# Decoder block on eight cores: PSUM banks of the attention stage dealt out anew, and two weight loads moved in the queue

**Profiler page.** One profiled execution on the slowest core, in us unless ns is written; L12 is line 12 of the kernel. 1 busy time (PEld: TensorE's weight loads), 2 busy tenths in 40 slices (PEclk: granted clock), 3 DMA queues, 4 the chain that ended last, 5 costly groups with the idle time before them and its releaser, 6 DMA issues.

```text
span 2746.4 us, 53087 instructions; the slowest of 8 cores (2721.5 to 2746.4 us)
## 1 busy us (share of the span) xinstructions
PE 2530.6 (92%) x20544; PEld 1862.4 (68%) x20544; DVE 1206.7 (44%) x2723; ACT 799.7 (29%) x1519; POOL 102.9 (4%) x197
## 2 busy tenths in 40 slices
PE   1358999997999999997999999999999999999999
PEld 1236566575677777784666667966666666678888
DVE  2332556557555555553112114555555555531111
ACT  3322645544222222232110113543333333310000
POOL 0000000000000000000000000000000000000000
PEclk9999999999999999998999999999999999999999
DMA  8986324242344444436446457364445444466652
GB/s 199 220 145 108 56 58 93 44 100 47 75 98 102 98 103 94 94 91 149 88 88 111 90 93 174 127 144 82 90 86 103 79 81 92 82 126 135 136 125 76
DMA packets 70985, 287.04 MB, mean 105 GB/s; under 512 B 7378, under 2 KB 33362, under 8 KB 44114
## 3 DMA queue, kind: packets, MB, share of 16 engines
q0 software_dynamic: 27792, 195.08, 39.9%
q1 hardware_dynamic: 42948, 88.56, 10.1%
HBM read 457.71 MB, written 20.97 MB: 174 GB/s over the span
## 4 chain that ended last, share of the span: by engine, by line
PE 87%; DMA 7%; DVE 3%; issue 2%; ACT 1%; SPq 0%; DVEq 0%; POOL 0%; ACTq 0%; POOLq 0%
PE ps L568 36%; PE ps L781 12%; PE ps L923 11%; PE ps L881 4%; PE ps L677 4%; PE ps L787 4%; PE ps L681 4%; DMA A<-xw 3%; DMA slab<-w_ada 2%; PE ps L635 2%; PE ps L790 2%; PE ps L622 1%; PE ps L685 1%; PE ps L582 1%; DMA slab<-w_in 1%
## 5 line engine op out<-in xcount | busy, mean ns | idle before, releaser
L568 PE MATMUL ps<-hT,slab 128*128 128x343 bf16 (+2 forms) x6432 | 944.1, 309 | 14.6 <-DMA slab<-w_ret_br 11.3
L568 PEld LDWEIGHTS ps<-hT,slab 128*128 128x128 bf16 x6432 | 624.0, 97 | 329.9 <-issue 15.2
L781 PE MATMUL ps<-slab,hT 128*128 128x256 bf16 x3072 | 361.3, 273 | 0.1
L781 PEld LDWEIGHTS ps<-slab,hT 128*128 128x128 bf16 x3072 | 297.5, 98 | 36.9 <-issue 1.8
L923 PE MATMUL ps<-slab,A 128*128 128x256 bf16 x2816 | 307.6, 273 | 0.0
L923 PEld LDWEIGHTS ps<-slab,A 128*128 128x128 bf16 x2816 | 275.5, 98 | 31.9
L1142 ACT ACTIVATE hT<-ps,A 128x341 f32<-128x341 f32 (+1 forms) x264 | 167.6, 637 | 414.4 <-PE ps L568 348.1
L1550 DVE SCALAR_TENSOR_TENSOR hT<-ps,A,hT 128x341 f32<-128x341 f32 (+1 forms) x264 | 151.2, 573 | 234.3 <-ACT hT L1142 234.3
L977 ACT ACTIVATE A<-ps,C 128x384 bf16<-128x384 f32 (+3 forms) x264 | 137.7, 528 | 138.6 <-PE ps L622 130.0
L1553 DVE SCALAR_TENSOR_TENSOR hT<-ps,A,hT 128x341 f32<-128x341 f32 (+1 forms) x264 | 151.3, 573 | 28.2 <-DVE hT L1550 0.9
L1071 ACT ACTIVATE A<-ps 128x342 f32<-128x342 f32 x96 | 43.6, 456 | 333.8 <-PE ps L568 332.1
(11 more groups left out here) (170 smaller groups left out, 2505.5 us busy)
## 6 DMA issues: line engine op xcount, KB each, us to landing
slab<-w_ada POOLq DMA_DIRECT2D x48, 1024.0 KB, 14.4
slab<-w_in POOLq DMA_DIRECT2D x44, 1024.0 KB, 9.3
slab<-w_up POOLq DMA_DIRECT2D x44, 1024.0 KB, 8.2
A<-xw SPq DMA_DIRECT2D x16, 1024.0 KB, 16.4
A<-rot SPq DMA_DIRECT2D x32, 512.0 KB, 4.9
slab<-w_down POOLq DMA_DIRECT2D x16, 1024.0 KB, 9.6
A<-rot SPq DMA_DIRECT2D x24, 342.0 KB, 3.5
slab<-w_kq POOLq DMA_DIRECT2D x8, 1024.0 KB, 9.0
```

What stands on the lines that cost most here:

```text
L568: i = t.matmul(out, sl[:, kc, m * 128:(m + 1) * 128], rhs(kc), start=kc == 0, stop=kc == nk - 1)
L781: ins = t.matmul(p[:, u * 256:(u + 1) * 256], h_tile(2 * g + u + (8 if what == "g" else 0), kc), sl[:, kc, :], start=kc == 0, stop=kc == N ...
```

**Old kernel.**

| | before |
|---|---|
| time, median of 3 runs | 2856.39 us (2753.2 to 2920.67) |
| profiled execution, its own time | 2747.91 us |
| its span (slowest of 8 cores) | 2746.4 us (others from 2721.5) |
| PE busy | 2530.6 us, 92% |
| VectorE busy | 1206.7 us, 44% |
| ScalarE busy | 799.7 us, 29% |

**Computes.**

```python
h = rms_norm(x, norm1_g) * (1 + scale1) + shift1
qa, ka, va, qr, kr, vr, gr, ga_logit, gb_logit = split(h @ w_in)
qa = rms_norm(heads(qa), q_norm_g); ka = rms_norm(heads(ka), k_norm_g)
ya = moba_attention(qa, ka, heads(va), rel_bias) @ w_attn_br   # top 3 past blocks of 256 keys + own block
yr = retention(rotary(qr), rotary(kr) * d ** -0.5, vr)
yr = (head_group_norm(yr) * silu(gr)) @ w_ret_br
x = x + gate1 * ((sigmoid(ga_logit) * ya + sigmoid(gb_logit) * yr) @ w_o)
h2 = rms_norm(x, norm2_g) * (1 + scale2) + shift2
val, gt = split(causal_depthwise_conv(h2 @ w_up))
return x + gate2 * ((silu(gt) * val) @ w_down)      # shift, scale, gate come from silu(c) @ w_ada
```

**Modification.** The block sums rotate over banks 2, 6 and 7 where it was 6 and 7; the projections of the pairs, and those of the first retention head, rotate over banks 0 and 1 where it was 0, 1 and 2. The later retention heads keep three banks. The loads of w_o's slabs 0 and 1, which wait for the store of the last head's z, stand in the queue ahead of the second slab of w_ret_br where they stood ahead of the first.

```diff
-                            p_o = claim("O", z, nb, bank=6 + n_o % 2)
+                            p_o = claim("O", z, nb, bank=(2, 6, 7)[n_o % 3])
...
-                    p = claim("proj", pair, i, bank=i % 3)
+                    p = claim("proj", pair, i, bank=i % 2)
...
-                    p = claim("rp", h, i, bank=i % 3)
+                    p = claim("rp", h, i, bank=i % 3 if h else i % 2)
...
             for n, (w, r0, nk, c0) in enumerate(slabs):
-                if w == "w_ret_br" and c0 == 0:
+                if w == "w_ret_br" and c0 == 256:
                     load_wo(p, 0)
                     load_wo(p, 1)
```

**Predicted.** TensorE, busy for 92% of the span, was taken to bound the kernel. Terms of -11.3, -8, -8 and +18 us gave about -9 us against the profiled 2747.9 us: 2739 us, range 2722 to 2870 us.

**Outcome.** Run time went down by 0.56%.

The changed kernel takes 2737.83 us (median of 6 runs, from 2731.65) against 2752.33 us before (median of 6 runs, from 2750.05); the ratio is 0.9944, 95% interval 0.9933 to 0.9956, so 12 to 18 us less. In some executions of either kernel all cores of a die are granted a lower clock (the longest took 3115.66 us); the ratio leaves them out, and so the median of 2856.39 us shown ahead is not its base.

What follows compares the result with a forecast made beforehand.

Steps and rivals of the forecast that it cites:

- the first term: Start of the merge: with the w_o loads moved, TensorE's wait for the w_ret_br slab goes, all 11.3 us gained.
- The step on the other condition: First w_ret_br matmul: the reloaded z it also needs is there before TensorE is ready at about 1283 us.
- The PSUM terms: Banks in pairs and first retention head: 8.0 us and 8 us of waits removed, 18 us of stalls added.
- The added stalls in the first pair: k and q projections on two banks wait 0.7 to 1 us each for normalising: about 7.5 us.
- the other three pairs: Projections on two banks there: attention fills most of the gap, leaving stalls of 3.5 us a pair.
- The third bank for the block sums: Removes most of line 635's 8.0 us behind VectorE and some smaller waits: an estimated 8 us gained.
- The 8.0 us for the last piece of v: Next pair's first projection reused bank 0, costing 5.4 and 2.6 us; with bank 1 behind bank 0 these go.
- The strongest way to the other side: Attention fills nothing, all 13 norms of four pairs stall 1 us: 52 us against 27 of gains, 2773 us.

**Why the prediction came out right, and which of its terms were off.**

**The main cause.** The forecast was 2739 us, as -11.3 us for a weight load no longer held up, -8 and -8 us for PSUM waits removed, and +18 us for PSUM waits added. The time is 2737.8 us, 15 us less than before (ratio 0.9944), and the cause is the first term, in the main: with only the two w_o loads moved the kernel took 0.9945 of the time before, with only the banks changed 0.9989. GpSimd issues the weight loads in one order; the w_o loads waited 37 us for the store of the last head's z, and the first w_ret_br slab, which did not need that store, stood behind them. Put behind the w_o loads the slab was issued 21 us later and took 23.98 us to land where 8.2 us are its median, and TensorE waited 11.3 us for it. With w_o directly behind that slab, still at the same hour and beside the reload of z, the time was 0.9947: the order of the loads was the whole matter. Whether the late issue alone or only together with the slow transfer made the wait, no run tells. The Trainium skill, "DMA: Bandwidth & Descriptors", section "Anatomy of one DMA — SWDGE (gpsimd) path", states that any semaphore wait happens on the issuing sequencer before dispatch; the trace agrees, for the slab was issued at 1269.86 us, 1 us after the w_o loads that had waited 37 us.

**How near the number came is in part luck.** The forecast was 9 us less than the profiled execution of 2747.9 us, and the change is worth 12 to 18 us. That execution was 4.4 us faster than the median of the kernel before, 2752.3 us; the low base made up for most of the some 6 us that the sum left out.

**The step on the other condition held.** It said that z, read back from memory, would be there before TensorE was ready. After the change the first w_ret_br matmul follows the one before it without a wait, at 1283.5 us.

**The first term was too small, 11.3 us for 14.1 us.** It took the wait and left out what the wait does to the clock. On the slowest core the merge (the eight groups of gates, branch projections and merging) went from 369.5 to 355.4 us, 14.1 us: 11.3 us of wait and 2.8 us of slower matmuls behind it (336 matmuls in 51.62 us against 48.80, the first 5.7 us of them at a granted clock of 0.52 against 1.00). The Trainium skill, "TensorE: Matmul & The Clock Gate", section "HAM oscillation — how this bites in real kernels", describes work that starts cold behind a DMA wait; the trace agrees, with these 2.8 us. The cores did not all wait as long, 5.7 to 11.3 us for this slab; the four that waited 10.5 us and more were the four longest, and the time is that of the slowest core. (Four cores are the longest after the change too, by 13 us where it was 20, so this wait was only part of their lag.)

**The PSUM terms nearly cancel, as forecast, but with other sizes.** The sum was +2 us; with the banks alone changed the kernel was 3 us faster (1 to 6 us).

- The added stalls in the first pair were put at 7.5 us: the stalls are 7.7 to 9.2 us by core, and the stage went from 56.4 to 64.9 us on the mean of the cores, 8.5. No attention steps run between these projections, and reading off the trace when the bank is freed and when it is wanted gave nearly the right figure.
- In the other three pairs 3.5 us each were forecast, together 10.5 us more; that stage became 2.5 us shorter, 364.5 to 362.0. The stalls are there, some 5.9 us a pair, but most of them stand in for waits that were there before. The waits of TensorE in the third pair on the slowest core, before:

```profile
PE ps L574 <- DMA slab<-w_ada: 3.5, 1, 3.5
PE ps L681 <- DVE A L1322: 2.2, 1, 2.2
PE ps L635 <- DVE A L1229: 1.2, 2, 0.7
PE ps L654 <- ACT A L1002: 1.2, 2, 0.8
PE ps L635 <- DVE A L1225: 0.4, 1, 0.4
```

and after:

```profile
PE ps L685 <- DVE A L1283: 3.3, 4, 1.2
PE ps L681 <- DVE A L1283: 1.6, 2, 1.0
PE ps L677 <- DVE A L1283: 0.9, 1, 0.9
PE ps L654 <- DVE A L1274: 0.5, 1, 0.5
PE ps L654 <- DVE C L1331: 0.3, 1, 0.3
PE ps L654 <- issue: 0.2, 1, 0.2
```

That is 8.5 us before and 6.8 after. The weights of w_ada arrive at their own time, 3.5 us after TensorE wanted them; a TensorE that is stalled ahead of that point finds them there. The forecast named this for the first pair and forgot it for the others. That is still not the whole of it: from the first pair's v pieces to the end of the pairs TensorE's idle time rose, from 21.2 to 23.5 us on the mean of the cores, and the stage became shorter because the engine was busy for 338.5 us where it was 343.3, at a granted clock of 1.00 against 0.98 to 0.99. The forecast had no term for that.
- The third bank for the block sums was put at 8 us; taking it away again cost 8.6 us of the time (2757.65 against 2749.03 us) and 7.1 us in the profile's stages. That is the forecast size, though not by the way forecast: the waits of line 635 (the block-sum matmuls, for VectorE's accumulation) in good part turned into waits of line 622 (the logits) for ScalarE's exp. With that bank the waits under the first retention head fell by 3.1 us (21.0 to 17.9, slowest core of each run) and the stage by 7.4; the rest is a shorter busy time of TensorE, whose cause was not tried.
- The 8.0 us for the last piece of v, whose bank the next pair took at once, are gone from the waits. For the 2.6 us of them at the start of the first retention head this was no separate gain: with two projection banks and two block-sum banks the waits of line 635 there for the accumulation were 7.6 us where they were 4.9. What the 5.4 us between the pairs were worth by themselves, no run shows.

**The strongest way to the other side**, that every one of 13 normalisings in each of the four pairs stalls for 1 us, 52 us in all, did not come about: the trace has 33 such stalls, 27.0 us, 0.8 us each, and about a third of their sum (41.8 - 32.3 = 9.5 us) comes back as shorter waits for w_ada.

**The range**, 2722 to 2870 us, held the time. It was open upward because three runs of before spread by 168 us; six runs gave a median of 2752.33 us, and a range of some 25 us around the forecast would have done.

**What to carry to other kernels.**

A load that must wait did not only come late itself here: it held up the load behind it in its queue. From an engine's wait for a load go back to the load's issue, see what stood ahead of it in the queue and what that waited for, and move the load ahead if it does not share the condition; one place was enough here, and worth 15 us. (The longest idle times of the issuing engine do not point there: GpSimd idled for more than these 37.0 us at eleven other places.) A bank taken from one user and given to another moves waits about between engines, so its worth is read from the length of the stage or from a run with that one line undone, not from the row of waits that vanished: here some 16 us of bank waits vanished and 27 us appeared, and the banks alone made the kernel 3 us faster. And a base for a forecast in us is the median of several runs, not the one execution that was profiled.

**What was not expected of the hardware.**

An idle TensorE cost more here than the idleness: 11.3 us of waiting were followed by 2.8 us lost to slower matmuls (granted clock 0.52 in the first 5.7 us behind the wait). In the pairs the clock rose with the change: on the slowest core it was 0.97, 0.99 and 0.97 in the last three pairs before, and 0.98, 1.00 and 1.00 after, though its idle time from the first pair's v pieces on hardly fell (24.3 to 23.9 us). In that stage the three kernels with three projection banks had 0.98 or 0.99 on every core, the three with two banks 1.00 on 21 of 24 cores and 0.99 on the others. What changed with the banks is that a wait of 3.2 to 4.2 us for weights in each pair shrank or went, and stalls of about 1 us came; that this raised the clock is likely, but no run tries it by itself.
